# Three placements in a fused layer: weight sums on a second queue, half-sums a third later, and weights at the features' offset

**Profile.** How to read it: one execution, slowest core, us unless ns; L and a number is a source line. 1 busy time by engine, 2 the same in 40 slices (tenths; PEclk the granted TensorE clock), 3 DMA queues, 4 the chain that set the end, 5 groups by cost and what they waited for, 6 DMA issues and landing times. The chain is left out here.

```text
span 2654.8 us, 45838 instructions
## 1 busy us (share of the span) xinstructions
PE 2502.1 (94%) x14723; PEld 2305.4 (87%) x14723; DVE 1799.4 (68%) x3398; ACT 1122.4 (42%) x2112; POOL 199.0 (7%) x271
## 2 busy tenths in 40 slices
PE   6999988997999989997999989999799999999998
PEld 5888888997999978887999979999799997888786
DVE  5433445565777777778999986667777775355787
ACT  4454412224665552325555554444455453222231
POOL 0001100010101850110000000000000000000000
PEclk9999999998999989998999999999999999999999
DMA  6446545466644654647877779888678867575564
GB/s 206 147 141 204 170 155 182 161 217 160 154 109 124 215 185 152 213 154 252 268 242 248 250 234 297 258 253 261 209 259 257 265 197 207 137 215 140 163 168 137
DMA packets 459877, 528.55 MB, mean 199 GB/s; under 512 B 67690, under 2 KB 381324, under 8 KB 458338
## 3 DMA queue, kind: packets, MB, share of 16 engines
q1 hardware_dynamic: 439356, 464.21, 56.5%
q0 software_dynamic: 19408, 62.38, 7.3%
q10 hardware_dynamic: 998, 0.48, 0.1%
HBM read 342.66 MB, written 187.20 MB: 200 GB/s over the span
## 5 line engine op out<-in xcount | busy, mean ns | idle before, releaser
L2994 PE MATMUL fu_banks<-mo_fu_x_hi,mo_fu_w 128*128 128x354 f32 (+1 forms) x1848 | 609.1, 330 | 58.2 <-DVE fu_c L2951 40.3
L2996 PE MATMUL fu_banks<-mo_fu_x_hi,mo_fu_w 128*128 128x354 f32 (+1 forms) x1848 | 605.6, 328 | 0.0
L2995 PE MATMUL fu_banks<-fu_x_lo_rest,mo_fu_w 128*128 128x354 f32 (+1 forms) x1584 | 518.9, 328 | 0.0
L2994 PEld LDWEIGHTS fu_banks<-mo_fu_x_hi,mo_fu_w 128*128 128x128 f32 x1848 | 353.1, 191 | 69.3 <-issue 27.7
L2996 PEld LDWEIGHTS fu_banks<-mo_fu_x_hi,mo_fu_w 128*128 128x128 f32 x1848 | 353.0, 191 | 0.0
L2995 PEld LDWEIGHTS fu_banks<-fu_x_lo_rest,mo_fu_w 128*128 128x128 f32 x1584 | 302.3, 191 | 0.0
L3302 DVE TENSOR_TENSOR fu_fd_h_a<-fu_fd_h_raw,fu_fd_h_hi 128x768 fp32r<-128x768 f32 x108 | 95.7, 890 | 156.1 <-ACT fu_fd_h_hi L3257 155.8
L3257 ACT CAST fu_fd_h_hi<-fu_fd_h_raw 128x768 fp32r<-128x768 f32 (+1 forms) x116 | 88.1, 761 | 267.5 <-DMA fu_fd_h_raw<-fd_h_sum 106.3
L127 PE MATMUL pr_ps_y<-pr_w_hi,pr_xt_hi 128*128 128x512 f32 (+3 forms) x408 | 148.5, 364 | 4.7 <-DVE pr_xt_lo L404 4.7
L128 PE MATMUL pr_ps_y<-pr_w_lo,pr_xt_hi 128*128 128x512 f32 (+3 forms) x408 | 147.5, 362 | 0.0
L129 PE MATMUL pr_ps_y<-pr_w_hi,pr_xt_lo 128*128 128x512 f32 (+3 forms) x408 | 146.9, 360 | 0.0
(11 more groups left out here) (462 smaller groups left out, 6001.0 us busy)
## 6 DMA issues: line engine op xcount, KB each, us to landing
mo_fu_w<-fu_w_split SPq DMA_DIRECT2D x176, 512.0 KB, 4.7
fu_w_split<-mo_fu_w SPq DMA_DIRECT2D x44, 1024.0 KB, 4.1
fu_w_raw<-ffn_w_in SPq DMA_DIRECT2D x87, 512.0 KB, 5.5
fd_h_sum<-fu_half_sum SPq DMA_DIRECT2D x22, 528.0 KB, 6.3
pf_fdw_raw<-ffn_w_out SPq DMA_DIRECT2D x11, 1024.0 KB, 7.1
fd_w_sum<-pf_fdw_sum SPq DMA_DIRECT2D x11, 1024.0 KB, 4.8
fu_w_raw<-ffn_w_in SPq DMA_DIRECT2D x44, 256.0 KB, 5.3
x_rows<-pr_xr SPq DMA_DIRECT2D x16, 512.0 KB, 2.9
```

The costliest lines, as they stand in the source:

```text
L2994: pe.matmul(out, wh, xh, start=first and k == 0, stop=False, skip_group_check=True)
L2995: pe.matmul(out, wh, xl, start=False, stop=False, skip_group_check=True)
L2996: last = pe.matmul(out, wl, xh, start=False, stop=k == KH - 1, skip_group_check=True)
```

**Old kernel.**

| | before |
|---|---|
| time, median of 3 | 2656.88 us (2654.92 to 2657.43) |
| profiled execution: its own time / its span | 2656.61 us / 2654.8 us |
| TensorE busy | 2502.1 us (94%) |
| VectorE busy | 1799.4 us (68%) |
| ScalarE busy | 1122.4 us (42%) |
| DMA moved | 528.55 MB, mean 199 GB/s |
| HBM read / written | 342.66 / 187.20 MB |
| `pf_fdw_raw<-ffn_w_out` (the rows that are summed) | 11 loads of 1024 KB, 7.1 us to landing |
| `fd_w_sum<-pf_fdw_sum` (their sums) | 11 stores of 1024 KB, 4.8 us to landing |

**Task.**

```python
up, ffn_conv_state = causal_dwconv(x @ ffn_w_in, ffn_conv_prev, ffn_conv_w, ffn_conv_b)   # 1024 -> 2 * 2816
gate, val = split_cols(up, (D_FF, D_FF))
x = layer_norm(DN_ALPHA * x + (jax.nn.silu(gate) * val) @ ffn_w_out, ln2_g, ln2_b)        # 2816 -> 1024
```

**Patch.** Three things change. First, in the feature projection the rows of the down-projection's weights get two buffers, their loads and the stores of the sums are issued by ScalarE instead of SyncE, the sums are spread over groups 0 to 4 instead of 1 to 5, and the loop over groups is written out. Second, in the first third of the up-projection the half-sums of the first 20 tiles are no longer formed; all of `h` is stored plainly, and in the second third the pairs are loaded back, summed by VectorE and stored. Third, the down-projection's weight buffers are moved by 320 and 384 bytes, so that all of them start at the same offset modulo 512 bytes as the buffers of `h`.

```diff
+FD_WA, FD_WB = 320, 384
...
-        fdw_raw, fdw_sum = m.over("fdw_raw", raw_at, [P, 2, D]), m.over("fdw_sum", raw_at + 8 * D, [P, 4, 512])
+        fdw_raw, fdw_sum = m.over("fdw_raw", raw_at, [P, 2, 2, D]), m.over("fdw_sum", raw_at + 16 * D, [P, 4, 512])
...
+        FDW = {(0, 1): 0, (0, 4): 1, (1, 0): 2, (1, 2): 3, (1, 4): 4, (2, 1): 5, (2, 4): 6, (3, 1): 7, (3, 4): 8, (4, 0): 9, (4, 2): 10}
...
-            with eng.Fori(1, NG // 2) as i:
+            for i in range(1, NG // 2):
...
+        def load_fdw(eng, kk):
+            rows = d["ffn_w_out"].rearrange("(k e p) c -> k p e c", e=2, p=P)[kk]
+            eng.dma_start(fdw_raw[:, kk % 2], rows).then_inc(fdw_loaded[kk % 2], 16)
...
-                load_fdw(0)
+                for kk in range(2):
+                    load_fdw(sp, kk)
...
-                        kk = fdw_at(g, p, i, j)
-                        if kk is not None:
-                            sums_of(kk)
-                            if not (p if not isinstance(g, int) else kk == 2):
-                                load_fdw(kk + 1)
-                        if not isinstance(g, int) and p == 0 and j == 0:
-                            load_fdw(4 * i - 1)
...
+                    def behind(j):
+
+                        if (g, j - 1) in FDW:
+                            kk = FDW[g, j - 1]
+                            act.wait_ge(fdw_done, 4 * kk + 4)
+                            act.dma_start(d["fd_w_sum"][kk], fdw_sum[:].rearrange("p s c -> p (s c)")).then_inc(fdw_stored, 16)
+                            if kk + 2 < KF // 2:
+                                load_fdw(act, kk + 2)
...
                         if j >= 1:
                             silu(j - 1)
+                            behind(j - 1)
...
-        even_first = m.over("even_first", block_at[X_T2], [P, 354]), m.over("diff_first", block_at[X_T2] + 1440, [P, 354])
+        late_raw, late_sum = m.over("late_raw", block_at[X_T2], [P, 4, 352]), m.over("late_sum", block_at[X_T3], [P, 4, 352])
+
+        LATE = KF - 2
...
+                def load_late(j):
+
+                    pair = slice(j, j + 2) if isinstance(j, int) else bass.ds(j, 2)
+                    if not isinstance(j, int):
+                        sp.wait_ge(late_done, 2 * j)
...
+                    sp.dma_start(late_raw[:, 0:2], h_val[:, pair, 0:352]).then_inc(late_loaded, 16)
+                    sp.dma_start(late_raw[:, 2:4], h_mix[:, pair, 0:352]).then_inc(late_loaded, 16)
...
+                        if q == 1 and not (isinstance(j, int) and j >= LATE):
+                            if i == 1 and p == 0:
+                                load_late(j)
+                            if i == 6 and p:
+                                store_late(j)
...
+                    if q == NQ - 1:
+                        eng.wait_ge(late_stored, 16 * LATE)
...
                 def half_sums(q, j, p):
-                    u = KF * q + j
+                    if is_late(q, j):
+                        return
...
+                def late_sums(j):
+
+                    a11, a12, a21, a22 = (late_raw[:, i] for i in range(4))
+                    s1, s2, s4, s3 = (late_sum[:, i] for i in range(4))
...
+                    dve.tensor_tensor(s3, a11, a21, ALU.subtract).then_inc(late_done, 1)
+                    dve.tensor_tensor(s1, a21, a22, ALU.add).then_inc(late_done, 1)
...
+                    dve.tensor_tensor(s2, a22, s3, ALU.subtract).then_inc(late_done, 1)
...
+                    dve.tensor_tensor(s4, a12, s2, ALU.subtract).then_inc(late_done, 1)
...
+                    if q == 1 and p and not (isinstance(j, int) and j >= LATE):
+                        late_sums(j)
...
-        fd_wa = m.over("fd_wa", head_at, [P, 8, 2, 512], F32R)
-        fd_wb = m.over("fd_wb", head_at + 28 * KH * WX, [P, 3, 2, 512], F32R)
+        fd_wa = m.over("fd_wa", head_at + FD_WA, [P, 8, 2, 512], F32R)
+        fd_wb = m.over("fd_wb", head_at + 28 * KH * WX + FD_WB, [P, 3, 2, 512], F32R)
...
-        wb_at = start + 28 * 4 * FU_WX
+        wb_at = start + 28 * 4 * FU_WX + FD_WB
         wa_at = wb_at + 12288
```

More of the change, by code:

```diff
@@ L524, in project_features @@
         assert m.here() <= HEAD_AT
-        fdw_raw, fdw_sum = m.over("fdw_raw", raw_at, [P, 2, D]), m.over("fdw_sum", raw_at + 8 * D, [P, 4, 512])
+        fdw_raw, fdw_sum = m.over("fdw_raw", raw_at, [P, 2, 2, D]), m.over("fdw_sum", raw_at + 16 * D, [P, 4, 512])
+        assert 24 * D <= 16 * W
         d["fd_w_sum"] = nc.dram_tensor("fd_w_sum", (KF // 2, P, 4 * 512), F32, kind="Internal").ap()
[L528 to L536, removed]
+        fdw_loaded, fdw_done, fdw_stored = [m.sem("fdw_loaded0"), m.sem("fdw_loaded1")], m.sem("fdw_done"), m.sem("fdw_stored")
+        FDW = {(0, 1): 0, (0, 4): 1, (1, 0): 2, (1, 2): 3, (1, 4): 4, (2, 1): 5, (2, 4): 6, (3, 1): 7, (3, 4): 8, (4, 0): 9, (4, 2): 10}
         w_loaded = [m.sem(f"w_loaded{k}") for k in range(4)]
@@ L794, in step @@
                             silu(j - 1)
+                            behind(j - 1)
                     silu(NXBC - 1)
+                    behind(NXBC - 1)
                     if tail(g):
@@ L835, in sum_weights @@
                 def sum_weights(kk):
-                    b11, b12, b21, b22 = (fdw_raw[:, e, c:c + 512] for e in range(2) for c in (0, 512))
-                    dve.wait_ge(fdw_loaded, 16 * kk + 16)
+                    b11, b12, b21, b22 = (fdw_raw[:, kk % 2, e, c:c + 512] for e in range(2) for c in (0, 512))
+                    dve.wait_ge(fdw_loaded[kk % 2], 16 * (kk // 2 + 1))
                     wait_if(dve, fdw_stored, 16 * kk)
-                    alone(dve)
                     dve.tensor_tensor(fdw_sum[:, 0], b12, b11, ALU.subtract).then_inc(fdw_done, 1)
@@ L895, in step @@
                                                  op0=ALU.mult, op1=ALU.add).then_inc(conv_done, 1)
-                        kk = fdw_at(g, p, i, j)
-                        if kk is not None:
-                            sum_weights(kk)
+                        if (g, j) in FDW:
+                            sum_weights(FDW[g, j])
                     if tail(g):
@@ L2285, in ffn_up @@
     fd.update({name: [nc.alloc_semaphore(f"fd_{name}{i}") for i in range(n)] for name, n in (("w_loaded", 6), ("h_loaded", 4), ("h_stored", 2))})
-    fd.update({name: nc.alloc_semaphore(f"fd_{name}") for name in ("diff_stored", "sums_stored", "rest_stored")})
+    fd.update({name: nc.alloc_semaphore(f"fd_{name}") for name in ("diff_stored", "sums_stored", "rest_stored", "late_stored")})
     h_val, h_mix, h_sum, h_rest = (nc.dram_tensor(f"fd_{name}", shape, F32, kind="Internal").ap() for name, shape in (
@@ L2320, in ffn_up @@
         xb, xb_place = fu["xb"], m.sb("xb_place", [P, 7, KH, WX])
-        fd_wa = m.over("fd_wa", head_at, [P, 8, 2, 512], F32R)
-        fd_wb = m.over("fd_wb", head_at + 28 * KH * WX, [P, 3, 2, 512], F32R)
-        fd_wa_raw, fd_wb_raw = m.over("fd_wa_raw", head_at, [P, 8, 2, 512]), m.over("fd_wb_raw", head_at + 28 * KH * WX, [P, 3, 2, 512])
+        fd_wa = m.over("fd_wa", head_at + FD_WA, [P, 8, 2, 512], F32R)
+        fd_wb = m.over("fd_wb", head_at + 28 * KH * WX + FD_WB, [P, 3, 2, 512], F32R)
+        fd_wa_raw, fd_wb_raw = m.over("fd_wa_raw", head_at + FD_WA, [P, 8, 2, 512]), m.over("fd_wb_raw", head_at + 28 * KH * WX + FD_WB, [P, 3, 2, 512])
         block_at = [head_at + 4 * KH * WX * slot for slot in range(7)]
         half_sum = m.over("half_sum", block_at[X_T4], [P, 3, 354])
-        even_first = m.over("even_first", block_at[X_T2], [P, 354]), m.over("diff_first", block_at[X_T2] + 1440, [P, 354])
+        late_raw, late_sum = m.over("late_raw", block_at[X_T2], [P, 4, 352]), m.over("late_sum", block_at[X_T3], [P, 4, 352])
+        LATE = KF - 2
         x_hi, x_hi_place = fu["x_hi"], m.sb("x_hi_place", [P, 7, KH, WX])
@@ L2345, in ffn_up @@
         w_raw = m.sb("w_raw", [P, 2, 2, KD, P])
-        even_later = m.over("even_later", w_raw_at + 4 * KD * P, [P, 354]), m.over("diff_later", w_raw_at + 12 * KD * P, [P, 354])
+        evens = m.over("even_later", w_raw_at + 4 * KD * P, [P, 354]), m.over("diff_later", w_raw_at + 12 * KD * P, [P, 354])
         w_split = nc.dram_tensor("fu_w_split", (KF, 4, P, 2 * KH * P), F32, kind="Internal").ap()
@@ L2370, in ffn_up @@
         state_done, sums_done = m.sem("state_done"), m.sem("sums_done")
-        h_stored, states_stored, diff_stored, sums_stored, rest_stored = (fd[name] for name in (
-            "h_stored", "states_stored", "diff_stored", "sums_stored", "rest_stored"))
+        h_stored, states_stored, diff_stored, sums_stored, rest_stored, late_stored = (fd[name] for name in (
+            "h_stored", "states_stored", "diff_stored", "sums_stored", "rest_stored", "late_stored"))
+        late_loaded, late_done = m.sem("late_loaded"), m.sem("late_done")
         states_turned, states_done = m.sem("states_turned"), m.sem("states_done")
@@ L2410, in ahead, with is_late @@
             return (q, j + n)
-        def evens(q, j):
```

(93 more changed lines are left out.)

**Outcome.** Faster: a run takes 1.7% less time than it did.

The changed kernel takes 2612.09 us (median of 4, 2603.28 to 2618.16) against 2655.9 us before (median of 4, 2654.37 to 2657.43): the ratio is 0.9832, 95% interval 0.9803 to 0.9862, so 1.4 to 2.0% faster.

A forecast was written before the change was run, and what follows sets the result against it. VectorE was taken to hold TensorE back in the feature projection and the up-projection's first third, TensorE to limit the down-projection. -19 - 17 + 3 - 4 = -37 us, from 2656.9 to about 2620 us, 8 in 10 between 2600 and 2638.

The forecast's parts named there:

- Feature projection: Feature projection, 380 to 460 us: VectorE's 34.3 us wait for weight rows nearly vanishes, and TensorE's missing matmuls return; -19 us.
- First third of the up-projection: Up-projection, first third: VectorE sets the pace; four tensor_tensor fewer per pair of tiles save 19 us, counted as -17 us.
- Second third: Up-projection, second third: VectorE has 15 us free in 50 for the moved sums; waiting for the last stores may cost 3 us.
- the fear that I named for the slower side: Second third: added traffic makes weight loads late, 6 us lost per pair, 60 us over ten, about 2680 us; slower: 0.04.
- Last third: Up-projection, last third: the prediction gives no term for it.
- Down-projection: Down-projection, TensorE the limit: about 1,900 matmuls get up to 4 ns shorter with weights aligned to features, 7 us, counted as -4 us.

**Why the prediction was right in its total and off in four of its terms.**

I forecast 2620 us, 37 us less; it became 2612 us, 44 us less. The gain has no single cause. It is the sum of four parts that act in different stages and, as far as these sums show, hardly touch one another: in the traces the feature projection gives 12 us, the shifted half-sums 9 (20 won in the first third, 11 paid in the second), the earlier loads of the down-projection's weights 12, and the placement 10, together 43. Made alone, with nothing else changed, the four parts took off 0.70, 0.37, 0.52 and 0.35% of the time; the sum of 1.94% lies just within the interval of the whole, 1.38 to 1.97%. That the forecast total came so close is partly luck: in the traces two stages gave 7 and 8 us less than forecast, three gave 3, 12 and 6 us more.

Feature projection, forecast -19 us by removing the gap at 380 to 460 us in which TensorE starts too few matmuls: the step failed. The gap came forward to 340 to 420 us, with 178 matmuls missing in place of 158; over all of 340 to 500 us TensorE started 968 matmuls before and 965 after. VectorE's wait for rows (34.3 us) became a wait for the store of the sums before (16.1 us), because the change gave two buffers to the rows and left one to the sums, and three sums fall into group 1. I had taken a wait that ends for work that moves freely. The stage won 12 us in the trace all the same, at its other end: the last group lost a wait of 7.3 us and the time at the lower clock behind it. With this part of the change alone the timed runs gave 19 us (12 to 25), the number of the forecast, but the gap stood in that trace too (182 matmuls missing), so as far as that trace shows the number was met by luck.

Before the change TensorE's wait of 7.3 us ended 0.9 us after ScalarE had stood 10.0 us for a late store of a convolution. After the result I held that the loads for attention, which go out 37 us earlier in the changed kernel, had removed it. Held back behind the convolution that they had followed before, they left the stage at 331.6 us against 334.4, so the gain does not hang on them: ScalarE stood 8.0 us for such a store again, but 16 us earlier, and TensorE did not wait. In the last groups before the change VectorE had four sums to make and 11.6 us of waits for their rows, and trailed TensorE by 38 us into the last full group, against 34 us in the changed kernel and 25 us with the loads held back. That the sums come earlier is the likelier reason, argued from the traces and not tried by itself.

First third of the up-projection, forecast -17 us: it gave 19.9 us, and the mechanism was right. VectorE set the pace there, as its 46 busy us in 50 said, and pairs of tiles fell from about 31 to 28.6 us. The path there was not the forecast one: one tile became 5.9 us slower, as ScalarE stood 6.3 us for a store that landed late, a wait that I had not seen coming, and the other 21 tiles together gave 25.8 us, more than the 19 us of work that I had estimated. 5.1 us of that fell to the last two tiles, whose own half-sums stay; why, stays open.

Second third, forecast +3 us: the term was mis-sized, it is +10.9. I counted VectorE's free time and not the queue. The tiles with sums pay 0.28 us each, as little as VectorE's free time lets one expect, but ScalarE stood once for over 7 us behind a store that landed late (that tile lost 5.5 us), and the last tile but one lost 3.8 us more. Of the fear that I named for the slower side, that the added traffic would make the weight loads late, the DMA share did rise to 1.0, at 302 GB/s, and the weight loads still came in time.

Last third: forecast as untouched, and it gave 11.7 us. I did not price one line of the diff that issues the loads of the down-projection's first weights one tile earlier. Before, ScalarE stood 9.8 us for those rows, VectorE behind it, and tile 1 took 26.2 us; with that one line alone it took 14.4 us and the kernel 0.52% less. It was to be read before: among TensorE's waits (total us, times, longest) one for VectorE was 10.6 us long, the longest of 24, and I read only their total.

```profile
PE fu_banks L2994 <- DVE fu_c L2951: 40.3, 24, 10.6
```

Down-projection, forecast -4 us from weights that lie as far into 512 bytes as the features do: the mechanism was right, and the term was mis-sized; the stage gave 10.2 us, and 9.8 with the placement alone. The page gives the duration of a matmul, which fell by 5 ns, but these matmuls overlap, and what counts is the interval between their starts: from 234.2 to 227.7 ns for the first large buffer. Over 1,936 matmuls 6 ns make some 12 us. I had also taken up to 4 ns where the rows lay 7 apart (397 and 390), without a reason, and then nearly halved the gain out of doubt whether the place in the step explained it. With the features moved and these weights left where they were, the weights that came to lie 0 bytes from the features, modulo 512, fell to 389 ns and those that came to 448 stayed at 394.

The Trainium skill (TensorE: Matmul & The Clock Gate, "Step-by-step: what each phase is for") says that TensorE reads its two operands through two independent ports, so that "Loading the next tile's weights doesn't steal SBUF read bandwidth from the running matmul". The traces do not bear this out in full: with the same work, matmuls of 512 columns follow one another after some 227 or some 233 ns, depending on how the two operands' addresses stand to each other. That the two reads hinder each other would fit this, but no run shows it. The measurement decides.

**What to carry to other kernels.**

A long list of waits hides single ones: look for the longest wait of each pair of engines, not for the total alone, and ask which load was issued too late; here one line moved by one tile was worth in the traces as much as a rebuilt stage (11.7 us and 12). Before counting on a wait to vanish, follow the loop of buffers round: with two buffers on one side and one on the other, the wait moves to the one. Where TensorE is the limit, compare the intervals between starts of otherwise equal matmuls across buffers, and try the two operands at equal offsets modulo 512 bytes.

**What the runs showed of the hardware.**

Matmuls of 512 columns over 128 rows take, over all runs, 226 to 229 ns on average from start to start where weights and features lie 0 or 256 bytes apart modulo 512, and 232 to 234 ns at 128, 192 and 448; other distances were not tried. Moving the features instead of the weights gave the same, so it is the relation that counts. Why it is so, no run shows. In the kernel before, the one buffer at 0 ran at 228.9 ns and not at 227; why, no run shows either.

The granted clock differs between executions of the same kernel: the mean was between 0.978 and 0.986 in four executions of the changed kernel, which took 2603 to 2618 us. The Trainium skill (TensorE: Matmul & The Clock Gate, "What's actually happening") says that the number of matmuls at the lower clock changes from run to run of one kernel; these executions fit that. One stage can differ as much: the scan, which none of these kernels changes, took 123.2 us at a mean granted clock of 0.89 in the profiled execution of before and 114.4 us at 0.99 in that of the kernel with the features moved. In its first 20 us the clock was 0.66 in the one and 1.00 in the other, behind an idle gap of TensorE of 2.3 us in both. Over the eight traces the scan took 114.4 to 125.9 us. So the gain that one pair of profiles shows (53 us here) can be some 10 us off that of the medians (44 us).
